# One pipeline of 64 attention jobs in the mixers, with the projections dealt out anew

## What was changed

The 64 jobs become one pipeline (`jobs(0, 64)`), so that turns 32 to 34 mix the last stick-breaking jobs with the first NSA jobs. Chunks 6 and 7 go from the list beside the first jobs to the one beside `prep`, which has 23 turns now. The first NSA jobs (turns 35 to 47) run beside the list `alone`, which holds what stood between the pipelines, and turns 48 and later run beside the output projection. The compressed outputs `co` and `coy` stand at other jobs. Chunk 14 is gone: the 12 gate columns fill places of chunk 1 that held the swapped rope columns, and the swap is a product with a 32x32 matrix (`swp`). The bias table is stored for the other order and read with a negative stride, without `rev`. All `idle` steps in the mixers' list are gone, one slab of `win` as well, and five of the last nine passes stand ahead of the transposes of group 0, the other four behind.

```diff
@@ -39,7 +39,7 @@
 
-_CON = [("id", 128), ("ones", 128), ("bd", 128), ("mc", 128), ("ms", 128), ("cos", 512), ("sin", 512), ("oh", 640), ("rev", 128)]
+_CON = [("id", 128), ("ones", 128), ("bd", 128), ("mc", 128), ("ms", 128), ("cos", 512), ("sin", 512), ("oh", 640), ("swp", 32)]
 COFF = {}
...
@@ -68,7 +68,7 @@
 
-    L = [("win", i) for i in range(9)] + [("cw1", 0), ("cw1", 1), ("win", 9), ("cw1", 2), ("cw1", 3), ("win", 10)]
+    L = [("win", i) for i in range(9)] + [("cw1", 0), ("cw1", 1), ("win", 9), ("cw1", 2), ("cw1", 3)]
     L += [("wout", i) for i in range(4)] + [("woutb", 0)]
...
@@ -181,7 +181,7 @@
 
-CHUNKS = (0, 1, 2, 10, 11, 12, 3, 4, 5, 13, 6, 7, 8, 9, 15, 16, 17, 18, 19, 20, 14)
+CHUNKS = (0, 1, 2, 10, 11, 12, 3, 4, 5, 13, 6, 7, 8, 9, 15, 16, 17, 18, 19, 20)
 PLACE = {c: i for i, c in enumerate(CHUNKS)}
...
@@ -195,6 +195,9 @@
     return [[("w", c, q, parts)] for q in range(parts)]
+
+
+CO_TURNS = {46: 0, 48: 1, 54: 2, 62: 3}
...
@@ -210,11 +213,11 @@
             j = k - 3
-            if j >= 32 and j % 8 == 6:
-                turn.append(("co", j // 8 - 4))
+            if j in (46, 48, 54, 62):
+                turn.append(("co", CO_TURNS[j]))
             turn.append(("av", j))
-            if j >= 32 and j % 8 == 7:
-                turn += [("coy", j // 8 - 4), ("gsq", 0, j // 8 - 4)]
+            if j in (47, 49, 55, 63):
+                turn += [("coy", CO_TURNS[j - 1]), ("gsq", 0, CO_TURNS[j - 1])]
         out.append(turn)
...
@@ -227,16 +230,16 @@
 def mix_steps():
-    prep = [[("rope",), ("lsq",)], [("lsum",)], [("lrs",)], [("idle", 1, 5, 10)], [("q",)], [("kv",)], [("qe",)], [("kve",), ("kre",)], [("vml",)],
-            [("vmle",), ("nsq", 0), ("nsq", 1), ("nsq", 2)], [("nsum", 0), ("nsum", 1), ("nsum", 2)], [("nrs",)],
+    prep = [[("lsq",)], [("lsum",)], [("lrs",), ("swp",), ("rope",)], [], [("gx",)], [], [("q",)], [("kv",)], [("qe",)], [("kve",), ("kre",)],
+            [("vml",)], [("vmle",), ("nsq", 0), ("nsq", 1), ("nsq", 2)], [("nsum", 0), ("nsum", 1), ("nsum", 2)], [("nrs",)],
             [("nsc",), ("ksq", 0), ("ksq", 1)], [("kk",), ("ksum", 0), ("ksum", 1), ("ksq", 2), ("ksq", 3)],
             [("ksum", 2), ("ksum", 3), ("qsq", 0), ("qsq", 1)], [("qsum", 0), ("qsum", 1), ("qsq", 2), ("qsq", 3)],
-            [("qsum", 2), ("qsum", 3)], [("krs",)], [("ks",)]]
-    one = chunk(10) + chunk(11) + chunk(12) + chunk(3) + chunk(4) + chunk(5) + chunk(13)
+            [("qsum", 2), ("qsum", 3)], [("krs",)], [("ks",)], [], []]
+    one = chunk(10) + chunk(11) + chunk(12) + chunk(3) + chunk(4) + chunk(5) + chunk(13) + chunk(6) + chunk(7)
     one = behind(one, (0, ("bias",)), *((4 * n + 1, ("tok", c)) for n, c in ((4, 3), (5, 4), (6, 5))),
                  *((4 * n + 2, ("toke", c)) for n, c in ((4, 3), (5, 4), (6, 5))))
-    two = chunk(6) + chunk(7) + chunk(8) + chunk(9)
-    two = behind(two, *((h + 2, ("rev", h)) for h in range(4)), *((h + 3, ("reve", h)) for h in range(4)), (4, ("pad",)), (8, ("t8add",)))
+    two = [[]] + chunk(8) + chunk(9) + [[], [], []]
+    two = behind(two, (0, ("pad",)), (2, ("tok", 14)), (3, ("toke", 14)), (8, ("t8add",)))
     cmps = [[[("cmp", x, q)] for q in range(4)] for x in range(2)]
...
@@ -244,23 +247,22 @@
 
-    J = behind(jobs(0, 32), *((22 + 4 * i, ("gsq", 2, i)) for i in range(4)))
+    J = behind(jobs(0, 64), *((22 + 4 * i, ("gsq", 2, i)) for i in range(4)))
     out = [x for turns in zip(chunk(0, 8), chunk(1, 8)) for t in turns for x in t]
     out += [x for t in chunk(2) for x in t]
-    out += interleave((prep, 19), (one, 28))
-    out += [("idle", 2, 4, 6)]
-    out += interleave((J[:16], 16), (two, 16))
+    out += interleave((prep, 23), (one, 36))
+    out += interleave((J[:16], 16), (two, 12))
     out += [("zeros",), ("bl", 0), ("bl", 1)]
-    out += interleave((J[16:], 19), (three, 34))
-    out += [("w", 14, 0, 4), ("brs",)] + [("w", 14, q, 4) for q in range(1, 4)] + [("idle", 3, 4, 6), ("bre",)]
-    four = [[("kct",), ("tok", 14)], [("toke", 14), ("idle", 4, 1, 12), ("gt", 4)], [("csoft",), ("gte", 4)], [("gt", 5)],
-            [("cl",), ("gte", 5)], [("gt", 6)], [("cexp",), ("gte", 6)], [("cw",), ("gt", 7)], [("gte", 7)], [("cT",)], [("cTe",)]]
+    out += interleave((J[16:35], 19), (three, 34))
+    alone = [[("brs",)], [], [("bre",)], [("kct",)], [], [("csoft",)], [("cl",), ("gt", 4)], [("gte", 4), ("cexp",), ("gt", 5)],
+             [("cw",), ("gte", 5)], [("cT",), ("gt", 6)], [("cTe",), ("gte", 6)], [("gt", 7)], [("gte", 7)]]
+    out += interleave((J[35:48], 13), (alone, 13))
     passes = [[("wo", c, q)] for c in range(8) for q in range(6)]
     passes = behind(passes, *((6 * c + 6, ("wor", c)) for c in range(7)))
-    early, late = four + passes[:-9], passes[-9:]
-    out += interleave((jobs(32, 64), 35), (early, len(early)))
-    out += [("grs",)] + [x for t in late for x in t] + [("wor", 7), ("gt", 2), ("gt", 3), ("gte", 2), ("gte", 3)]
-    return out
+    early, late = passes[:-9], passes[-9:]
+    out += interleave((J[48:], 19), (early, len(early)))
+    out += [("grs",)] + [x for t in late[:5] for x in t] + [("gt", 2), ("gt", 3), ("gte", 2), ("gte", 3)]
+    return out + [x for t in late[5:] for x in t] + [("wor", 7)]
...
@@ -472,7 +475,7 @@
         M.oh = [M.yf[0:32, 512:1024], M.yf[0:32, 1536:1664]]
-        M.rev = M.yf[:, 2304:2432]
+        M.swp = M.yf[64:96, 2304:2336]
         M.i32 = M.yf[:, 2432:2464]
...
@@ -790,8 +793,7 @@
             if q == 0:
-                live[c] = pe_project(pe, P, ("w", c), ("win", PLACE[c] // 2), PLACE[c] % 2, normed(P, "mix"),
-                                     M=12 if c == 14 else 128, parts=parts)
+                live[c] = pe_project(pe, P, ("w", c), ("win", PLACE[c] // 2), PLACE[c] % 2, normed(P, "mix"), parts=parts)
             next(live[c])
...
@@ -805,6 +807,7 @@
         elif kind == "q":
+            pe.wait_ge(Z.mla, 64)
             pe.wait_ge(Z.lat, 1)
...
@@ -848,22 +851,28 @@
             c = step[1]
-            src, p = (M.stage, 128) if c < 14 else (M.tB, 12)
-            o, b = take(step, 7)
-            pe.wait_ge(*banks.evac(("w", c)))
+            o, b = take(step, 3 if c == 3 else 7)
+            if c == 14:
+                src, g = M.tB, slice(96, 108)
+                pe.wait_ge(Z.gx, 1)
+            else:
+                src, g = M.stage, slice(0, 128)
+                pe.wait_ge(*banks.evac(("w", c)))
+            p = g.stop - g.start
             for j in range(4):
-                t = tr(o[:, j * p:(j + 1) * p], src[0:p, j * 128:(j + 1) * 128], ident[0:p, 0:p])
+                t = tr(o[:, j * p:(j + 1) * p], src[g, j * 128:(j + 1) * 128], ident[g, g])
             t.then_inc(Z.full[b], 1)
+        elif kind == "swp":
+            o, b = take("swp", 4)
+            pe.wait_ge(*banks.evac(("w", 1)))
+            pe.wait_ge(Z.oh, 48)
+            mm(o[64:96, :], M.swp, M.cq[1][64:96, :], start=True, stop=True).then_inc(Z.full[b], 1)
         elif kind == "bias":
             pe.wait_ge(Z.nsin, 48)
             pe.wait_ge(Z.oh, 48)
             for x, n in enumerate((512, 128)):
                 o, b = take(("bias", x), 2 + x)
                 mm(o[0:4, 0:n], M.rel[:, :], M.oh[x], start=True, stop=True).then_inc(Z.full[b], 1)
-        elif kind == "rev":
-            o, b = take(step, 7)
-            pe.wait_ge(Z.sc2, 16)
-            mm(o[:, :], M.rev, M.T8[:, step[1], :], start=True, stop=True).then_inc(Z.full[b], 1)
         elif kind == "qk":
...
@@ -972,7 +981,7 @@
         elif kind == "yasum":
-            o, b = take("ya", 5)
+            o, b = take_mm("ya")
             pe.wait_ge(Z.yasq, 2)
...
@@ -1394,9 +1403,7 @@
             elif c == 1:
-                act.wait_ge(*banks.full(("w", 1)))
-                act.act(M.cq[1], PS[b][:, :], ACT.Copy)
-                act.act(M.tB[64:96, :], PS[b][96:128, :], ACT.Copy).then_inc(Z.evac[b], 1)
+                act_copy(act, P, ("w", 1), M.cq[1])
             elif c == 2:
...
@@ -1422,15 +1429,14 @@
                 t.then_inc(Z.evac[b], 1)
-            elif c == 14:
-
-                act.wait_ge(*banks.full(("w", 14)))
-                act.act(M.tB[0:12, :], PS[b][0:12, :], ACT.Exp, scale=-1.0).then_inc(Z.evac[b], 1)
             elif c in (15, 18):
                 if c == 18:
                     act.wait_ge(*banks.evac(("w", 17)))
                 act.wait_ge(*banks.full(("qk", 15)))
                 act_copy(act, P, ("w", c), M.va)
+        elif kind == "gx":
+            act.wait_ge(*banks.evac(("w", 1)))
+            act.act(M.tB[96:108, :], M.cq[1][96:108, :], ACT.Exp, scale=-1.0).then_inc(Z.gx, 1)
         elif kind == "kre":
...
@@ -1503,8 +1509,6 @@
                 act.act(M.t8[:, lo:lo + n], PS[b][0:4, 0:n], ACT.Copy, scale=8.0).then_inc(Z.evac[b], 1)
-        elif kind == "reve":
-            act_copy(act, P, ("rev", step[1]), M.T8[:, step[1], :])
         elif kind == "qk":
...
@@ -1564,6 +1568,7 @@
             k = 4 * g + i
+            act.wait_ge(*banks.full(("tok", 14)))
```

(39 more changed lines are left out.)

## The program it belongs to

```python
h = rms_norm(x, norm1_w)
cols = split_cols(h @ w_in, IN_SIZES)     # 256x3 conv, 256 q + 6x64 k/v + 12 gates (NSA), 192+128+32 (MLA), 256x3 (SB)
y_a = b_gate * (causal_conv3(c_gate * u) + conv_b)
# NSA: bias = rel_bias[t5_bucket(distance)]; the same table serves the compressed, selected and window branch
o = softmax(q @ k.T * scale + bias) @ v                # 4 heads x 4 query blocks x 2 branches: 32 jobs
out = g[..., 0:1] * o_cmp + g[..., 1:2] * o_slc + g[..., 2:3] * o_win      # g = sigmoid(gate_logits)
# MLA: low-rank q and kv are normed, projected up, 32 of 96 dims rotated (rope), normed again
k_r = x1 * cos - x2 * sin, x1 * sin + x2 * cos
o = causal_softmax(q @ k.T) @ v                         # 4 x 4: 16 jobs
# stick-breaking attention
o = (sigmoid(z) * cumprod_reverse(sigmoid(-z))) @ v     # 4 x 4: 16 jobs
x = x + rms_norm(concat(y_a, y_b, y_c, y_d) by group) @ w_out
```

## The kernel as it stood

| | before |
|---|---|
| median of 3 runs | 2077.86 us (2074.8 to 2078.07) |
| profiled execution, span | 2072.8 us |
| TensorE busy | 1999.2 us (96%) |
| VectorE busy | 1189.7 us (57%) |
| ScalarE busy | 763.7 us (37%) |
| chain that ended last | PE 88%, DVE 6%, ACT 3%, issue 2%, DMA 1% |
| HBM read | 219.85 MB |

### Its profile

The page is one execution under the profiler, slowest core; times in us unless marked ns, Lnnn a source line. Parts: engine busy times, 40 slices in busy tenths (PEclk is TensorE's granted clock), DMA queues, the critical chain, the costliest instruction groups (busy, mean ns, idle before and its releaser), DMA issues.

```text
span 2072.8 us, 23191 instructions
## 1 busy us (share of the span) xinstructions
PE 1999.2 (96%) x9352; PEld 1568.8 (76%) x9352; DVE 1189.7 (57%) x1881; ACT 763.7 (37%) x1050; POOL 0.2 (0%) x4
## 2 busy tenths in 40 slices
PE   5999999899999999999999999999999999999997
PEld 4567678688888865667888888787877778888886
DVE  5225555766655468856655654466777856343434
ACT  4565545532232331244332323333343444232231
POOL 0000000000000000000000000000000000000000
PEclk9999989999999999999999999999999999999999
DMA  6112311254545224512545442221111122222221
GB/s 227 59 41 82 122 41 42 83 212 175 199 195 203 95 83 127 152 45 97 204 193 203 183 182 102 91 82 61 45 58 61 41 102 82 102 102 96 96 73 41
DMA packets 41490, 232.13 MB, mean 112 GB/s; under 512 B 6244, under 2 KB 7172, under 8 KB 15656
## 3 DMA queue, kind: packets, MB, share of 16 engines
q1 hardware_dynamic: 41000, 230.11, 30.5%
q10 hardware_dynamic: 384, 0.55, 0.1%
HBM read 219.85 MB, written 2.11 MB: 107 GB/s over the span
## 4 chain that ended last, share of the span: by engine, by line
PE 88%; DVE 6%; ACT 3%; issue 2%; DMA 1%; SPq 0%; DVEq 0%; ACTq 0%
PE ps L654 23%; PE ps L655 22%; PE ps L656 22%; PE ps L702 3%; PE ps L1131 2%; PE ps L1036 2%; PE ps L882 2%; PE ps L904 1%; PE ps L1164 1%; PE ps L888 1%; PE ps L1152 1%; PE ps L691 1%; DVE cy L2252 1%; PE ps L688 1%; PE ps L687 1%
## 5 line engine op out<-in xcount | busy, mean ns | idle before, releaser
L654 PE MATMUL ps<-hh,wh 128*128 128x512 f32 x1378 | 561.2, 407 | 10.8 <-DVE wl L1825 3.1
L656 PE MATMUL ps<-hh,wl 128*128 128x512 f32 x1378 | 539.4, 391 | 0.0
L655 PE MATMUL ps<-hl,wh 128*128 128x512 f32 x1378 | 539.0, 391 | 0.0
L1825 DVE TENSOR_TENSOR wl<-raw,wh 128x2048 fp32r<-128x2048 f32 (+2 forms) x188 | 342.9, 1827 | 151.0 <-ACT wh L139 150.9
L139 ACT ACTIVATE wh<-raw 128x2048 fp32r<-128x2048 f32 (+2 forms) x168 | 284.9, 1699 | 330.1 <-PE ps L656 234.6
L654 PEld LDWEIGHTS ps<-hh,wh 128*128 128x128 f32 x1378 | 259.9, 189 | 82.5 <-issue 26.9
L656 PEld LDWEIGHTS ps<-hh,wl 128*128 128x128 f32 x1378 | 259.0, 188 | 56.5
L655 PEld LDWEIGHTS ps<-hl,wh 128*128 128x128 f32 x1378 | 259.7, 188 | 52.1 <-issue 3.4
L1899 DVE SCALAR_TENSOR_TENSOR xT<-ps,mod,xT 128x512 f32<-128x512 f32 x80 | 59.7, 749 | 160.7 <-PE ps L656 155.5
L654 PE MATMUL ps<-ffnHh,wh 128*128 128x512 f32 x256 | 99.6, 389 | 0.0
L655 PE MATMUL ps<-ffnHl,wh 128*128 128x512 f32 x256 | 99.6, 389 | 0.0
(11 more groups left out here) (377 smaller groups left out, 2676.6 us busy)
## 6 DMA issues: line engine op xcount, KB each, us to landing
raw<-in_m SPq DMA_DIRECT2D x64, 1024.0 KB, 4.9
raw<-in_ada SPq DMA_DIRECT2D x48, 1024.0 KB, 4.7
raw<-in_ffn SPq DMA_DIRECT2D x32, 1024.0 KB, 6.9
raw<-in_hin SPq DMA_DIRECT2D x20, 1024.0 KB, 4.7
raw<-in_win SPq DMA_DIRECT2D x11, 1024.0 KB, 6.6
raw<-in_cin SPq DMA_DIRECT2D x8, 1024.0 KB, 4.9
cus<-cu SPq DMA_DIRECT2D x112, 66.0 KB, 2.0
xT<-in_xT SPq DMA_DIRECT2D x16, 256.0 KB, 4.7
```

The lines of the kernel that those rows point to most:

```text
L654: pe.e.matmul(out, wh[:, k, c], xh(k), start=i == 0, stop=False)
L655: pe.e.matmul(out, wh[:, k, c], xl(k), start=False, stop=False)
L656: t = pe.e.matmul(out, wl[:, k, c], xh(k), start=False, stop=i == n - 1)
L1825: t = dve.e.tensor_tensor(P.WL[p % NSPLIT][:, k, :], P.raw[n % NRAW][:, k, :], P.WH[p % NSPLIT][:, k, :].bitcast(F32), ALU.subtract)
```

## A guess before measuring

TensorE was taken as the limit, dense while projections fill the attention pipelines, with losses at the seams. Gains of 20 us ahead of the seam and 20 at and behind it, less 2, gave 2040 us, between 2022 and 2062.

## Timing with the edit

Change in run time: -0.5%.

| | before | changed |
|---|---|---|
| median | 2076.33 us (2074.49 to 2078.07, 4 runs) | 2065.47 us (2062.33 to 2069.99, 4 runs) |
| ratio | | 0.995, 95% interval 0.9937 to 0.9962 |
| profiled execution | 2072.8 us | 2068.2 us |

The change makes the kernel faster by 11 us, where 36 to 38 were forecast. The profiled execution of the changed kernel is the slowest of its four, so the trace shows less of the gain (4.6 us) than the times do.

What follows compares the result with a forecast made beforehand.

Steps and rivals of the forecast that it cites:

- the reversal: Ahead of the seam: removing the bias table's reversal, four float32 products with 512 columns, saves an estimated 4 us.
- steps out of turn: Deduction from the whole sum for turns that go out of step: 2 us off the 40 us.
- The stretch at the seam stays at 33 us, set by VectorE's busy time.: From 250 to 285 us: 13 small jobs at about 1.2 us of VectorE each join 17.2 us, giving 33 us.
- Ahead of the seam 20 us.: Before the seam: idle matmuls 12.3, reversal 4, gaps 7, clock 2, less 5 for swap product and remaining waits.
- All idle matmuls stand on the path that sets the end.: Four runs of idle matmuls in the mixers, 23.9 us, all counted as on the path that sets the end.
- 16 small jobs leave the stage behind the seam, 14 us and 3 us of clock.: Stage of 73 us behind the seam: 16 small jobs leave, about 14 us of TensorE and 3 us of clock gained.
- The new tail gives 2 to 3 us.: End of the mixers: the last passes' residual, now behind the last transposes, should give 2 to 3 us.
- Gate chunk: At the seam: its 24 matmuls cost 5.4 us, counted as already paid out to the 13 jobs.
- The two chunks moved beside the first norms: At the first norms: two more chunks fill the 4.4 us wait and some 3 us like it, 7 us of gaps.
- The rival: 13 jobs at 5 us a turn, lower clock: 33 us given back, 2085 us with late first jobs; slower given 0.04.

## Review

### Why the prediction was wrong

The prediction had the direction right and the size wrong by more than three times: 2040 us with a range from 2022 to 2062, measured 2065.47.

**The main cause of the measured gain** is work that is gone. The kernel before with only the gate columns in chunk 1, the bias table read backwards and the first transpose on bank 3 took 2061.72 us (0.9932 of before, 14 us faster). The whole change takes 2065.47 us (0.995), so the rest of it costs 4 us by the medians (the intervals, 0.9917 to 0.9947 and 0.9937 to 0.9962, overlap). How they divide (13.4 us at the last job) is read from one trace: 2.7 us ahead of the first attention job, 5.3 us from job 0 to job 16, where the reversal was, 6.7 us from job 31 to job 35, where the gate chunk was, less 1.3 us between jobs 16 and 31.

**Where the forecast was missed.** The seam is what stands between the stick-breaking jobs (up to 31) and the large NSA jobs (from 48). The NSA jobs from 32 to 47 are the small ones. These are the gains in us, from the profiled executions of the kernel before and of the changed one; the last row ends at their spans, 2072.8 and 2068.2 us, and that execution is the slowest of the changed kernel's four. The end of the seam is 285 us in the kernel before, the boundary that the prediction used, and the start of job 48 in the changed one.

| stretch | starts at, before and changed | forecast | measured |
|---|---|---|---|
| up to job 31 | 0, 0 | 20 | 11.1 |
| job 31 to the end of the seam | 235.9, 224.8 | 0 | -9.6 |
| from there to the last product of a job | 285, 283.5 | 17 | 13.2 |
| the tail, up to the FFN | 357.3, 342.6 | 3 | -5.9 |
| from the FFN to the end | 389.3, 380.5 | 0 | -4.2 |
| steps out of turn | | -2 | |
| sum | | 38 | 4.6 |

The step that failed most is the seam: 13 more jobs were to fit into it at no cost, and it cost 9.6 us. The wait at the first norms and the tail, 8.9 us each short of their forecasts, and the clock behind the mixers, 4.2 us, come next.

**"The stretch at the seam stays at 33 us, set by VectorE's busy time."** It took 43.6 us for 13 jobs, 3.35 us a turn. The reading under it was wrong: of the 64 jobs seven (32 to 38) start between 261 and 285 us in the kernel before, so the stretch of 35 us was not free of jobs, and the 41.2 us of VectorE behind it belong to the 25 jobs that start there, not to 32. Nor was busy time the limit: VectorE was busy 23.4 of 44 us. What was missed is that the engines work in one fixed order. The inverse roots hold ScalarE for 4.4 us and the scaling of the finished groups (`bre`) holds VectorE for 4.6 us; a job's copy and softmax stand behind them, and TensorE waits 3.8 and 4.2 us. Another 5.9 us it waits ahead of the transposes of finished groups, which share PSUM bank 7. The granted clock falls to 0.50, so that the 32 small products of the compressed branch take 6.2 us instead of 3.3. With short blocks of idle matmuls in the first two waits the stretch took 39.0 us, so 3 to 5 us of the 10.6 us of error are the clock's; the time (2066.49 us, 0.9951) did not show them. How the rest divides between the chain of one job, the two bursts and the bank was not tried.

**"Ahead of the seam 20 us."** The trace shows 11.1 us at job 31. The reversal was sized at 4 us, and the stretch it stood in is 5.3 us shorter without it and the copies it waited for. But the wait at the first norms (4.4 us), which two more chunks were to fill, grew to 7.5 us, and the clock was granted at 0.50 for 6.8 us behind it. It was no lack of filling: the transpose stood in TensorE's order ahead of the filling, and its bank was held by a norm's sum. With this one transpose on bank 3 the changed kernel took 2057.78 us (0.9908), about 8 us less, and job 31 started 18.2 us ahead of the kernel before, close to the 20. That is the largest single piece that the change left lying.

**"All idle matmuls stand on the path that sets the end."** 12.3 of their 23.9 us were a term ahead of the seam; the other 11.6 us were counted as paid out to the 13 jobs. The step held for most of the first and hardly for the second. With all four blocks left out of the kernel before, its first job started 8.9 us earlier, but the stretch of the seam from job 31 to job 35 was only 1.2 us shorter: new waits of 1.8 and 4.1 us came up there, and the products behind ran at the lower clock. Nor did the gain last: the kernel took 2080.62 us, a ratio of 1.001 (0.9996 to 1.0024), at a mean granted clock of 0.980 to 0.986 against 0.989 to 0.992. At the seam these blocks had held up the clock: from 235 to 275 us it was granted at 0.74 without them and at 0.98 with them, and the sum had no term for losing it.

**"16 small jobs leave the stage behind the seam, 14 us and 3 us of clock."** That stage did become 13.2 us shorter, from 72.3 to 59.1 us, though only nine of the 16 small jobs had started in it before. But the jobs cost time where they went: in the kernel before they ran beside passes of the output projection that filled their waits, 32.3 us from job 35 to job 48, against 43.6 us without any, and the passes they no longer share stretch the 16 large jobs (48 to 63) from 42.4 to 49.1 us. From job 31 to job 63 the changed kernel takes 107.8 us against 112.8, and 106.2 us with two pipelines again and the gate chunk still gone. The one pipeline brought nothing: the ratio without it is 0.9955, with it 0.995.

**"The new tail gives 2 to 3 us."** From job 63 to the FFN it costs 7.3 us in the trace against the kernel before, and 5.9 us against the changed kernel with the old order, where this stretch took 42.0 us. Five passes (3.4 us) do not cover the way from the last job to the transposes, so TensorE waits 3.16 us and the passes behind run at 0.50; the last residual, no longer hidden by the transposes, holds up the next pass by 2.27 us. In the time the old order gains 2 us (0.9941 against 0.995), which is within the intervals.

**Gate chunk.** Its 24 matmuls were sized rightly from a dense stretch (5.4 us; the stretch from job 31 to job 35 was 6.7 us shorter without it), but the sum counted them as already used up by the 13 jobs. By that stretch they were the largest piece of the gain from removed work.

**The two chunks moved beside the first norms.** Moved alone on the kernel before, in place of the first two blocks of idle matmuls, they brought nothing (1.0004, 0.9995 to 1.0014): the products of the reversal then waited 6.3 us for their table instead of 1.8. Without the reversal it is otherwise. Against the kernel with only the gate and the reversal changed, job 16 starts 3.1 us earlier in the changed kernel (170.0 against 173.1 us), and 11.5 us earlier with the transpose on bank 3 as well. So this part of the schedule does gain; the seam and the tail gave it back.

**The rival** of the prediction (bare turns of 5 us, a late start of the first jobs, a lower clock, 2085 us) named the mechanisms that acted: a turn took 3.35 us, the first job started at 133.4 instead of 132.6 us, and the clock over the execution was 0.983 to 0.988 against 0.989 to 0.992. It was given too little weight within the sum.

**What stays open.** In each profiled execution of this study but that of before the clock also falls somewhere between 750 and 800 us, in code that the change does not touch, also in kernels that kept all idle matmuls, so these falls can't be put down to their absence alone. Which of the seams falls in which execution was not settled. Nor was any part put together with another than in these runs: the kernel with the bank, the tail and the transposes of the seam all mended was not measured.

### What to carry to other kernels

Idle matmuls on the chain of waits are in part a placeholder: before counting them as a gain, ask what the product behind them waits for and what the clock does without them (here 12.3 us of them were worth 8.9 us ahead of the first job and 11.6 us were worth 1.2 us at the seam, and the whole kernel gained nothing). A gain from removed work was the safe part of this sum; a gain from reordering has to be read from who waits for whom in each engine's fixed order, and bursts on ScalarE or VectorE (inverse roots with table loads, a row of scalings) are priced by how long they hold one job, not by busy time. Filling does not help a wait that stands ahead of it in TensorE's order: look at which PSUM bank the waiting product takes and who holds it, since one bank number was worth about 8 us here. And test a part together with what it depends on: two chunks moved alone brought nothing here, where work that the full change removes was left waiting.

### What the runs showed of the hardware

- TensorE's pace at the two clocks: products of 512 columns start 0.43 us apart at a granted clock of 0.50 and 0.23 us apart at 1.00 in the same tail of the changed kernel. By the Trainium skill, TensorE: Matmul & The Clock Gate, section Wait — 56ns, not 53.3ns?, they start 426.7 ns apart at the lower clock and 215.7 ns at the full one. The trace agrees on the first; on the second it is some 7% slower here and some 4% slower in a dense stretch of the kernel before (0.224 us).
- The kernel without idle matmuls in the mixers scattered more: its ten executions lie between 2069.44 and 2082.32 us with clocks of 0.986 to 0.980, the slower ones at the lower clocks, while fourteen of the kernel with them lie between 2074.34 and 2079.21 us.
- A chunk of 12 output columns cost TensorE as much as one of 128: in the kernel before its matmuls took 0.39 us each, with a start every 0.23 us, and so did those of 128 columns.
- At the same work from job 16 to job 31, five traces took about 54.8 us at a granted clock of 1.00 and five about 56.1 us at 0.97; which of the two a kernel showed did not follow from whether it kept its idle matmuls.
